# Half of each third expert matrix in whole precision, the gate by one activation function, expert loads in 8 KB pieces

## The chip, the cores and the metric

The kernel runs on one core of a Trainium2 chip. The metric is the device time of one execution in microseconds (us), and of several runs the median.

## The reference, cut to what matters

One layer: a mixer (recurrence and attention), then an MoE feed-forward part with 64 experts over 1,024 tokens, 8 experts a token, all in float32. The change touches only the routed experts. Rows are sorted by expert and cut into blocks of 128; each block is gathered, put through its expert and added back:

```python
def body(acc, blk):
    tok, wt, e = blk
    xb = x_pad[tok]
    hb = jax.nn.silu(xb @ w1_e[e]) * (xb @ w3_e[e])
    yb = (hb @ w2_e[e]) * wt[:, None].astype(xb.dtype)
    return acc.at[tok].add(yb.astype(acc.dtype)), None
```

Here xb is 128x1024, w1_e[e] and w3_e[e] are 1024x256 and w2_e[e] is 256x1024.

## The kernel before, in words

The program has one instruction stream for each engine, written by hand, with semaphores between them. The mixer takes the first half of the time, then the router and the shared expert follow, and from about 1,454 us on the routed experts, one block of 128 rows after another. Their number is known only at run time; the loops `Fori(0, np_)` take two blocks a turn, and each instruction stream reads its expert's buffer number and load counts from a table in SBUF (`expert_raw` L511 on, a load of a register from `tbrow`).

A product in `split` (L764) takes three matmuls of rounded halves: each operand is cut into an exact part in the short format (h) and what is left (l), and h*h, h*l and l*h are summed. So each expert weight has to be cut too: ScalarE copies it to h (`up_exact` L1388, `down_exact` L1400), and then whole minus h is written as l. VectorE does that for the first and second matrix in four chunks of 128x1024 a block (`up_rest` L1882) and for half of the third (`down_rest` L1890); GpSimd does the other half of the third (`down_rest` L730).

For a block g, TensorE does in this order, in one turn of its loop (L1106 to L1112): `turn_block(g-1)`, two transposes of the hidden rows; `block_up(g)`, 8 x 3 matmuls of 512 columns; `turn_rows(g+1)`, eight 128x128 transposes of the gathered rows `xg`; `block_down(g-1)`, 2 halves x 2 x 3 matmuls of 512 columns. In `turn_rows` and `turn_block` the data are the stationary operand and the identity is the moving one.

VectorE's order in a turn (L1918 to L1927): `hidden_rest(g-1)`, `down_rest(g-1)`, two chunks of `up_rest(g+1)`, `hidden_block(g)` (two multiplies: sigmoid by gate row, and that by the other product), `rows_rest(g+1)` (what is left of the turned rows, two of 128x512), and the last two chunks of `up_rest(g+1)`. ScalarE's order is in `tail` (L1432): the gate's sigmoid, the exact part of the turned rows, weight chunk 3, the exact hidden rows, two halves of the third matrix, weight chunk 0, the scaling of the output before, weight chunks 1 and 2. GpSimd gathers rows (`gather` L715), does its `down_rest` and adds outputs in memory (`add` L721).

SyncE issues the loads of weights, in order (L606 to L609): `next_up` waits until the last chunk of an expert's first two matrices is cut, then loads 2 x 1 MB for the expert two further on; `next_down` waits until its third matrix is cut, then loads 1 MB. Each buffer (`W13`, `W2`) holds two experts. Partition p receives rows p, 128+p, ... of the first two matrices, so each piece in memory is one row of 256 floats, 1 KB; of the third matrix a piece is 4 KB.

```python
                sp.dma_start(W13[:, b, :, 0:FE], a["w1_e"][0, ds(e, 1)].rearrange("o (k p) f -> p (o k) f", p=P))\
```

## Time and profile before

| What | us |
|---|---|
| median of 3 runs | 2618.25 (2611.18 to 2619.2) |
| profiled execution, its own time | 2607.63 |
| its span | 2606.0 |
| TensorE busy (PE) | 2311.8 (89%) |
| VectorE busy (DVE) | 1658.7 (64%) |
| ScalarE busy (ACT) | 1409.4 (54%) |
| GpSimd busy (POOL) | 824.6 (32%) |

The profiled execution is one run, taken by the hardware profiler; its span is from the first to the last instruction. Shares are over the whole span, while the change lies in its last 1,150 us. PE rows are matmuls, PEld rows the loads of the stationary operand; a matmul's duration overlaps the next one, so that the distance between two starts counts and not the sum of durations. The letter q behind an engine's name (SPq) is its instruction queue. Line numbers are those of the kernel before.

### The profile page before, as it was taken

To read this page: it belongs to the slowest core of one execution; us is meant where nothing else is said; L and a number is where in the kernel's file an instruction comes from. 1 tells how busy PE (TensorE), PEld (TensorE's weight loads), DVE (VectorE), ACT (ScalarE), POOL (GpSimd) and SP (SyncE) were. 2 spreads that over 40 slices of the span, in tenths; PEclk is the share of its full clock that TensorE was granted. 3 is DMA by queue.
4 is the path that set the end of the run, shared out by engine and by line. 5 is a ranking of instruction groups with operands and counts; after the bars stand their busy time and mean duration, and the time that the engine had idled before them with its cause. 6 is when DMAs were issued, how large, how long until landed. Compare 5 with 4: busy or idle time off the path is not lost.

```text
span 2606.0 us, 41235 instructions
## 1 busy us (share of the span) xinstructions
PE 2311.8 (89%) x10796; PEld 1794.8 (69%) x10796; DVE 1658.7 (64%) x2228; ACT 1409.4 (54%) x2076; POOL 824.6 (32%) x661
## 2 busy tenths in 40 slices
PE   4999999999999989989779488899999998988992
PEld 3777888987777768844644376777777777776771
DVE  6567212025455441542381488899999989988995
ACT  5168211136666551003301377788888878877883
POOL 1000000000000001000107365666676666666662
PEclk7999999999999999999679799999999999999996
DMA  6111123101011016650303389969799799899985
GB/s 245 55 47 43 50 73 112 34 25 41 33 41 57 33 54 263 224 190 10 114 8 115 100 274 359 348 157 289 211 280 332 210 295 310 269 298 327 286 263 176
DMA packets 292142, 433.31 MB, mean 166 GB/s; under 512 B 12931, under 2 KB 232348, under 8 KB 291773
## 3 DMA queue, kind: packets, MB, share of 16 engines
q1 hardware_dynamic: 247628, 268.90, 29.7%
q0 software_dynamic: 44224, 163.27, 22.6%
q8 instruction: 50, 0.82, 0.1%
q14 instruction: 32, 0.25, 0.0%
q10 hardware_dynamic: 208, 0.07, 0.0%
HBM read 353.35 MB, written 79.37 MB: 166 GB/s over the span
## 4 chain that ended last, share of the span: by engine, by line
PE 56%; DVE 11%; issue 10%; DMA 9%; ACTq 5%; ACT 4%; POOL 3%; DVEq 2%; SPq 0%; POOLq 0%
PE PS L767 14%; PE PS L769 13%; PE PS L768 13%; DMA W<-in_w_e_dram 7%; PE PS L974 4%; DVE W13l L1732 4%; PE PS L878 3%; PE PS L928 2%; POOL slot_table_dram L712 2%; ACTq L517 2%; ACTq L513 2%; ACT W13h L1396 2%; PE PS L906 1%; PE PS L829 1%; PE PS L1014 1%
## 5 line engine op out<-in xcount | busy, mean ns | idle before, releaser
L1732 DVE TENSOR_TENSOR W13l<-W,W13h 128x1024 fp32r<-128x1024 f32 x408 | 560.3, 1411 | 64.7 <-ACT W13h L1396 64.4
L1396 ACT ACTIVATE W13h<-W 128x1024 fp32r x408 | 418.5, 1051 | 48.2 <-DMA W<-in_w_e_dram 37.1
L767 PE MATMUL PS<-W13h,xTh 128*128 128x512 f32 x808 | 326.4, 404 | 85.2 <-DVE xTl L1732 84.9
L734 POOL TENSOR_TENSOR W2l<-W,W2h 128x1024 fp32r<-128x1024 f32 x101 | 281.3, 2785 | 135.9 <-ACT W2h L1405 133.3
L767 PE MATMUL PS<-hH,Wh 128*128 128x512 f32 x768 | 317.2, 413 | 6.4 <-DVE hL L1533 6.1
L769 PE MATMUL PS<-W13h,xTl 128*128 128x512 f32 x808 | 318.3, 394 | 0.0
L768 PE MATMUL PS<-W13l,xTh 128*128 128x512 f32 x808 | 317.7, 393 | 0.0
L769 PE MATMUL PS<-hH,Wl 128*128 128x512 f32 x768 | 301.2, 392 | 0.0
L768 PE MATMUL PS<-hL,Wh 128*128 128x512 f32 x768 | 300.6, 391 | 0.0
L767 PEld LDWEIGHTS PS<-W13h,xTh 128*128 128x128 f32 x808 | 153.4, 190 | 134.6 <-issue 105.6
L1732 DVE TENSOR_TENSOR W2l<-W,W2h 128x1024 fp32r<-128x1024 f32 x101 | 237.7, 2354 | 0.5 <-issue 0.2
L1507 DVE TENSOR_TENSOR Wl<-Wraw,Wh 128x1024 fp32r<-128x1024 f32 x64 | 78.2, 1223 | 241.7 <-ACT Wh L1143 241.3
L727 POOL DMA_INDIRECT moe_sum_dram<-yo,sidx x101 | 178.0, 1762 | 116.5 <-POOL sidx L724 60.9
L1405 ACT ACTIVATE W2h<-W 128x1024 fp32r x202 | 203.0, 1053 | 9.4
L767 PEld LDWEIGHTS PS<-hH,Wh 128*128 128x128 f32 x768 | 144.6, 188 | 65.9 <-issue 31.0
L767 PE MATMUL PS<-W2h,hTh 128*128 128x512 f32 x404 | 169.2, 419 | 21.4 <-ACT yo L1425 12.9
L769 PEld LDWEIGHTS PS<-W13h,xTl 128*128 128x128 f32 x808 | 153.3, 190 | 33.6
L768 PEld LDWEIGHTS PS<-W13l,xTh 128*128 128x128 f32 x808 | 153.7, 190 | 29.2
L658 POOL DMA_DIRECT2D heads_hi_dram<-oTh x8 | 4.3, 533 | 515.6 <-ACT oTh L1284 515.6
L769 PEld LDWEIGHTS PS<-hH,Wl 128*128 128x128 f32 x768 | 144.7, 188 | 31.6
L768 PEld LDWEIGHTS PS<-hL,Wh 128*128 128x128 f32 x768 | 145.1, 189 | 27.2 <-issue 1.9
L769 PE MATMUL PS<-W2h,hTl 128*128 128x512 f32 x404 | 160.9, 398 | 0.0
(302 smaller groups left out, 4523.7 us busy)
## 6 DMA issues: line engine op xcount, KB each, us to landing
W<-in_w_e_dram SPq DMA_DIRECT2D x192, 1024.0 KB, 10.3
Wraw<-in_w_in_dram SPq DMA_DIRECT2D x56, 512.0 KB, 3.7
AW<-in_w_ada_dram POOLq DMA_DIRECT2D x12, 2048.0 KB, 13.5
XS<-in_x_dram SPq DMA_DIRECT2D x4, 1024.0 KB, 8.2
Wraw<-in_w_proj_rnn_dram SPq DMA_DIRECT2D x8, 512.0 KB, 3.7
gated_dram<-gateT POOLq DMA_DIRECT2D x8, 512.0 KB, 3.6
heads_hi_dram<-oTh POOLq DMA_DIRECT2D x8, 512.0 KB, 2.9
heads_lo_dram<-oTl POOLq DMA_DIRECT2D x8, 512.0 KB, 3.5
```

What stands on the lines that cost most here:

```text
L513: return eng.value_load(tbrow[0:1, ds(4 * g, 1)], min_val=0, max_val=1)
L727: pool.indirect_dma_start(acc, bass.IndirectOffsetOnAxis(sidx[:, b:b + 1], 0), yo[:, b, :], None, compute_op=ALU.add).then_inc(ro["st"], 16)
L734: pool.tensor_tensor(W2l[1][:, :], W2[:, ds(par, 1), 1, :].rearrange("p o n -> p (o n)"), W2h[:, 1, :].bitcast(fp32), ALU.subtract).then_i ...
L767: pe.matmul(dst, lh, rh, start=first, stop=False)
L768: pe.matmul(dst, lh, rl, start=False, stop=False)
L769: return pe.matmul(dst, ll, rh, start=False, stop=last)
L878: last = pe.matmul(pair(c)[:, n0:n1], QK[h % 2][c * HD:(c + 1) * HD, 0, qt * P:(qt + 1) * P], QK[h % 2][c * HD:(c + 1) * HD, 1, n0:n1], st ...
L974: last = pe.matmul(PS[:, 2 * p + half, :], MG[:, k, t * P:(t + 1) * P], W[:, :, k, :], start=(k == 0), stop=(k == KT - 1))
L1396: act.activation(W13h[:, b, 2 * c:2 * c + 2, :], W13[:, ds(par, 1), 2 * c:2 * c + 2, :].rearrange("p o k n -> p (o k) n"), ACT.Copy)\
L1405: act.activation(W2h[:, f, :], W2[:, ds(par, 1), f, :].rearrange("p o n -> p (o n)"), ACT.Copy)\
L1507: dve.tensor_tensor(Wl[:, r % 2, :, :], Wraw[:, t % 4, :, :], Wh[:, r % 2, :, :].bitcast(fp32), ALU.subtract).then_inc(s_lo, 1)
L1732: dve.tensor_tensor(out_, whole, exact.bitcast(fp32), ALU.subtract).then_inc(s, 1)
```

## The change

1. The first two matrices of an expert are loaded so that partition p receives rows 8p to 8p+7, one piece of 8 KB. The buffers W13, W13h and W13l get another order of axes, and the sum over the 1,024 rows of the matrix now takes rows 8p+k together for each k. So `turn_rows` reads every eighth column of `xg`: 128 floats that lie 32 bytes apart.
2. Of the third matrix only rows 0 to 127 are cut in two. The other half is multiplied whole: one float32 matmul a half of the output, with moving operand W2 and stationary operand hTf, a whole copy of the hidden rows. GpSimd's `down_rest` goes, and one of ScalarE's two copies. TensorE now reads the raw buffer, so it needs the buffer number (a register load in `block_down`), and `next_down` waits for its products (`ro["dn"]`) instead of for GpSimd.
3. The gate is one Silu on ScalarE instead of Sigmoid and a multiply on VectorE.

```diff
@@ -108,18 +108,19 @@
-        W13 = at("W13", 32, [P, 2, KT, 2 * FE])
-        W13h = at("W13h", 0, [P, 2, KT, 2 * FE], f32r)
-        W13l = at("W13l", 112, [P, 2, KT, 2 * FE], f32r)
+        W13 = at("W13", 32, [P, 2, 2, KT, FE])
+        W13h = at("W13h", 0, [P, 2, 2, KT, FE], f32r)
+        W13l = at("W13l", 112, [P, 2, 2, KT, FE], f32r)
         W2 = at("W2", 96, [P, 2, FT, D])
-        W2h = at("W2h", TMP, [P, FT, D], f32r)
-        W2l = [at("W2l0", TMP + 8, [P, D], f32r), at("W2l1", TMP + 44, [P, D], f32r)]
+        W2h = at("W2h", TMP, [P, D], f32r)
+        W2l = at("W2l", TMP + 8, [P, D], f32r)
         xTh = at("xTh", TMP + 24, [P, KT, P], f32r)
...
         hbr = at("hbr", TMP + 41, [P, FE])
-        hTh = at("hTh", TMP + 42, [P, FT, P], f32r)
-        hTl = at("hTl", TMP + 43, [P, FT, P], f32r)
+        hTh = at("hTh", TMP + 42, [P, P], f32r)
+        hTf = at("hTf", TMP + 42 + .5, [P, P])
+        hTl = at("hTl", TMP + 43, [P, P], f32r)
         W2s = at("W2s", 112, [P, FT, D])
@@ -563,9 +563,9 @@
             def expert_up(e, b):
-                sp.dma_start(W13[:, b, :, 0:FE], a["w1_e"][0, ds(e, 1)].rearrange("o (k p) f -> p (o k) f", p=P))\
+                sp.dma_start(W13[:, b, 0, :, :], a["w1_e"][0, ds(e, 1)].rearrange("o (p k) f -> p (o k) f", p=P))\
                     .then_inc(s_up_loaded[b], 16)
-                sp.dma_start(W13[:, b, :, FE:2 * FE], a["w3_e"][0, ds(e, 1)].rearrange("o (k p) f -> p (o k) f", p=P))\
+                sp.dma_start(W13[:, b, 1, :, :], a["w3_e"][0, ds(e, 1)].rearrange("o (p k) f -> p (o k) f", p=P))\
                     .then_inc(s_up_loaded[b], 16)
@@ -599,7 +599,7 @@
                 hold(sp, s_w2l, last)
-                hold(sp, s_w2lp, last)
+                hold(sp, ro["dn"], last + 1)
                 expert_down(e + 2, b)
@@ -727,13 +727,6 @@
-            def down_rest(g):
-
-                par = expert_raw(pool, g)
-                hold(pool, s_w2h, 2 * g + 2)
-                pool.tensor_tensor(W2l[1][:, :], W2[:, ds(par, 1), 1, :].rearrange("p o n -> p (o n)"),
-                                   W2h[:, 1, :].bitcast(fp32), ALU.subtract).then_inc(s_w2lp, 1)
-
@@ -747,7 +740,6 @@
             gather(3, 1)
-            down_rest(0)
             lq.start, lq.n = 4, 0
@@ -755,7 +747,6 @@
                     gather(g + 3, j)
-                    down_rest(g)
                     add(g - 1, j, (2 * i + j) * 16 + 32)
@@ -1069,7 +1060,7 @@
                 for k in range(KT):
-                    last = pe.transpose(PS[:, k // 4, (k % 4) * P:(k % 4 + 1) * P], xg[:, b, k * P:(k + 1) * P],
+                    last = pe.transpose(PS[:, k // 4, (k % 4) * P:(k % 4 + 1) * P], xg[:, b, 0:D].rearrange("t (p k) -> t k p", k=KT)[:, k, :],
                                         ident[:, :])
@@ -1084,20 +1075,20 @@
                         hold(pe, s_wl, 4 * g + k // 2 + 1)
-                    last = split(PS[:, 2 + b, :], xTh[:, k, :], xTl[:, k, :], W13h[:, b, k, :], W13l[:, b, k, :],
+                    last = split(PS[:, 2 + b, :], xTh[:, k, :], xTl[:, k, :], W13h[:, b, :, k, :], W13l[:, b, :, k, :],
                                  k == 0, k == KT - 1)
...
             def block_down(g):
+                par = expert_raw(pe, g)
                 hold(pe, s_hl, g + 1)
                 hold(pe, s_w2l, g + 1)
-                hold(pe, s_w2lp, g + 1)
                 hold(pe, ro["ya"], g + 1)
                 for half in range(2):
-                    n0 = half * HALF
-                    for f in range(FT):
-                        last = split(PS[:, 4 + half, :], hTh[:, f, :], hTl[:, f, :], W2h[:, f, n0:n0 + HALF],
-                                     W2l[f][:, n0:n0 + HALF], f == 0, f == FT - 1)
+                    n = slice(half * HALF, (half + 1) * HALF)
+                    split(PS[:, 4 + half, :], hTh[:, :], hTl[:, :], W2h[:, n], W2l[:, n], True, False)
+                    last = pe.matmul(PS[:, 4 + half, :], hTf[:, :],
+                                     W2[:, ds(par, 1), 1, n].rearrange("p o n -> p (o n)"), start=False, stop=True)
                 last.then_inc(ro["dn"], 1)
@@ -1393,17 +1384,16 @@
                 for c in cs:
-                    act.activation(W13h[:, b, 2 * c:2 * c + 2, :],
-                                   W13[:, ds(par, 1), 2 * c:2 * c + 2, :].rearrange("p o k n -> p (o k) n"), ACT.Copy)\
+                    act.activation(W13h[:, b, :, 2 * c:2 * c + 2, :],
+                                   W13[:, ds(par, 1), :, 2 * c:2 * c + 2, :].rearrange("p o w k n -> p (o w) k n"), ACT.Copy)\
                         .then_inc(s_wh, 1)
...
                 hold(act, ro["dn"], g + 1)
-                for f in range(FT):
-                    act.activation(W2h[:, f, :], W2[:, ds(par, 1), f, :].rearrange("p o n -> p (o n)"), ACT.Copy)\
-                        .then_inc(s_w2h, 1)
+                act.activation(W2h[:, :], W2[:, ds(par, 1), 0, :].rearrange("p o n -> p (o n)"), ACT.Copy)\
+                    .then_inc(s_w2h, 1)
@@ -1413,11 +1403,12 @@
                 hold(act, ro["up"], g + 1)
-                act.activation(sgr[:, :], PS[:, 2 + b, 0:FE], ACT.Sigmoid).then_inc(ro["sg"], 1)
+                act.activation(sgr[:, :], PS[:, 2 + b, 0:FE], ACT.Silu).then_inc(ro["sg"], 1)
...
                 hold(act, ro["hT"], g + 1)
-                act.activation(hTh[:, :, :].rearrange("p f n -> p (f n)"), PS[:, 6, 0:FE], ACT.Copy).then_inc(s_hh, 1)
+                act.activation(hTf[:, :], PS[:, 6, P:2 * P], ACT.Copy).then_inc(s_hh, 1)
+                act.activation(hTh[:, :], PS[:, 6, 0:P], ACT.Copy).then_inc(s_hh, 1)
@@ -1884,13 +1875,13 @@
                     k = slice(2 * c, 2 * c + 2)
-                    rest(W13l[:, b, k, :], W13[:, ds(par, 1), k, :].rearrange("p o k n -> p (o k) n"), W13h[:, b, k, :],
+                    rest(W13l[:, b, :, k, :], W13[:, ds(par, 1), :, k, :].rearrange("p o w k n -> p (o w) k n"), W13h[:, b, :, k, :],
                          s_wl)
...
-                hold(dve, s_w2h, 2 * g + 1)
-                rest(W2l[0][:, :], W2[:, ds(par, 1), 0, :].rearrange("p o n -> p (o n)"), W2h[:, 0, :], s_w2l)
+                hold(dve, s_w2h, g + 1)
+                rest(W2l[:, :], W2[:, ds(par, 1), 0, :].rearrange("p o n -> p (o n)"), W2h[:, :], s_w2l)
@@ -1901,14 +1892,11 @@
                 hold(dve, ro["sg"], g + 1)
-                dve.tensor_tensor(sgr[:, :], sgr[:, :], PS[:, 2 + b, 0:FE], ALU.mult).then_inc(ro["t"], 1)
-                hold(dve, ro["t"], g + 1)
                 dve.tensor_tensor(hbr[:, :], sgr[:, :], PS[:, 2 + b, FE:2 * FE], ALU.mult).then_inc(ro["hb"], 1)
...
             def hidden_rest(g):
-                hold(dve, s_hh, g + 1)
-                rest(hTl[:, :, :].rearrange("p f n -> p (f n)"), PS[:, 6, 0:FE],
-                     hTh[:, :, :].rearrange("p f n -> p (f n)"), s_hl)
+                hold(dve, s_hh, 2 * g + 2)
+                rest(hTl[:, :], PS[:, 6, 0:P], hTh[:, :], s_hl)
...
             rows_rest(0)
```

The order on TensorE (PE) around the end of `turn_rows` and the start of `block_down`, before (W2l_101 and W2l_102 are the two buffers of what is left, W2h the exact part):

```order
L769 MATMUL PS<-W13h,xTl 128x512
L1072 MATMUL PS<-ident,xg 128x128 [waits s_xg1]
L1072 MATMUL PS<-ident,xg 128x128 x7
L767 MATMUL PS<-W2h,hTh 128x512 [waits s_hl,s_w2l,s_w2lp,s_ro_ya]
L768 MATMUL PS<-W2l_101,hTh 128x512
L769 MATMUL PS<-W2h,hTl 128x512
L767 MATMUL PS<-W2h,hTh 128x512
L768 MATMUL PS<-W2l_102,hTh 128x512
L769 MATMUL PS<-W2h,hTl 128x512
```

The same place in the change (W_99 is the raw third matrix, TENSOR_LOAD the load of a register):

```order
L760 MATMUL PS<-W13h,xTl 128x512
L1063 MATMUL PS<-ident,xg 128x128 [waits s_xg1]
L1063 MATMUL PS<-ident,xg 128x128 x7
L513 ISA
L513 TENSOR_LOAD tbrow
L513 ISA x2
L758 MATMUL PS<-W2h,hTh 128x512 [waits s_hl,s_w2l,s_ro_ya]
L759 MATMUL PS<-W2l,hTh 128x512
L760 MATMUL PS<-W2h,hTl 128x512
L1090 ISA
L1090 MATMUL PS<-W_99,hTf 128x512
```

Between the transposes and the first matmul of `block_down` stands a register load with its three helpers; one wait of four is gone, and the second group of three has become one matmul on whole operands.

The order on SyncE (SP) in the loop over experts, before (W_96 is the buffer of the first two matrices, W_99 that of the third):

```order
L566 ISA [waits s_wl]
L566 DMA W_96<-in_w_e_dram 128x8x256
L568 DMA W_96<-in_w_e_dram 128x8x256
L593 ISA
L593 TENSOR_LOAD pendi
L593 ISA x2
L572 ISA [waits s_w2l,s_w2lp]
L572 DMA W_99<-in_w_e_dram 128x2x1024
```

And in the change:

```order
L566 ISA [waits s_wl]
L566 DMA W_96<-in_w_e_dram 128x2048
L568 DMA W_96<-in_w_e_dram 128x2048
L593 ISA
L593 TENSOR_LOAD pendi
L593 ISA x2
L503 REGISTER_ALU [waits s_w2l]
L572 ISA [waits s_ro_dn]
L572 DMA W_99<-in_w_e_dram 128x2x1024
```

The loads stand in the same order; the third matrix's load now waits for TensorE's `block_down`, and the next expert's `next_up` is queued behind it.

## Rows read from the trace of the kernel before

**Rows 1.** The page: busy time over the span; ScalarE's copy: busy us, mean ns.
```profile
PE 2311.8 (89%) x10796; PEld 1794.8 (69%) x10796; DVE 1658.7 (64%) x2228; ACT 1409.4 (54%) x2076; POOL 824.6 (32%) x661
...
L1405 ACT ACTIVATE W2h<-W 128x1024 fp32r x202 | 203.0, 1053 | 9.4
```
**Rows 2.** Two stretches: length; busy time PE, PEld, DVE, ACT, POOL; clock; DMA share; GB/s.
```profile
1800.00:1900.00 100.00, 92.81 (x450) 75.76 (x449) 98.21 (x97) 84.04 (x107) 66.32 (x48) 1.00 0.82 239
...
2300.00:2400.00 100.00, 86.85 (x410) 70.01 (x409) 85.26 (x92) 76.05 (x99) 61.40 (x45) 0.98 1.02 332
```
**Rows 3.** The gate's line: count; ns min/median/max; first and last start.
```profile
L1416 ACT ACTIVATE sgr<-PS x101: 367/384/387, 1470.9 to 2547.8; 128x256 f32<-128x256 f32 x101
```
**Rows 4.** VectorE in order of time, one block: start us, us, what.
```profile
1806.62 1.28 DVE L1732 TENSOR_TENSOR xTl<-PS,xTh 128x512 fp32r<-128x512 f32 x2
...
1810.44 0.42 DVE L1732 TENSOR_TENSOR hTl<-PS,hTh 128x256 fp32r<-128x256 f32 x1 [0.28 <-issue]
1810.79 3.11 DVE L1732 TENSOR_TENSOR W2l<-W,W2h 128x1024 fp32r<-128x1024 f32 x1
1813.82 2.37 DVE L1732 TENSOR_TENSOR W13l<-W,W13h 128x1024 fp32r<-128x1024 f32 x2
1816.11 0.41 DVE L1904 TENSOR_TENSOR sgr<-sgr,PS 128x256 f32<-128x256 f32 x1
...
1817.00 1.28 DVE L1732 TENSOR_TENSOR xTl<-PS,xTh 128x512 fp32r<-128x512 f32 x2
1818.20 2.35 DVE L1732 TENSOR_TENSOR W13l<-W,W13h 128x1024 fp32r<-128x1024 f32 x2
```
**Rows 5.** W2l over the run: count, ns min/median/max.
```profile
L1732 DVE TENSOR_TENSOR W2l<-W,W2h x101: 1212/3086/3480, 1480.7 to 2554.6; 128x1024 fp32r<-128x1024 f32 x101
```
**Rows 6.** TensorE's starts in two blocks; in brackets idle time and its releaser.
```profile
1548.02 0.47 PE L767 MATMUL PS<-W13h,xTh 128*128 128x512 f32 x1 [0.57 <-DVE xTl L1732]
...
1553.59 1.03 PE L1072 MATMUL PS<-ident,xg 128*128 128x128 f32 x8
...
1557.22 0.38 PE L1079 MATMUL PS<-ident,hbr 128*128 128x128 f32 x2
```
**Rows 7.** The same view some 260 us later.
```profile
1813.84 1.03 PE L1072 MATMUL PS<-ident,xg 128*128 128x128 f32 x8
1814.63 0.48 PE L767 MATMUL PS<-W2h,hTh 128*128 128x512 f32 x1
...
1818.68 0.47 PE L767 MATMUL PS<-W13h,xTh 128*128 128x512 f32 x1 [0.83 <-DVE xTl L1732]
```
**Rows 8.** Stationary loads of the shared expert's products, whole float32, 64 matmuls.
```profile
L1025 PEld LDWEIGHTS PS<-WT,hT x128: 190/190/337, 1301.4 to 1424.3; 128*128 128x128 f32 x128
...
1387.18 0.19 PEld L1025 LDWEIGHTS PS<-WT,hT 128*128 128x128 f32 x1 [0.24 <-issue]
1387.61 0.19 PEld L1025 LDWEIGHTS PS<-WT,hT 128*128 128x128 f32 x1 [0.24 <-issue]
```
**Rows 9.** VectorE reductions over 512 elements: 256 bytes apart, and side by side.
```profile
L1811 DVE TENSOR_REDUCE M<-oh x8: 999/1000/1010, 1323.3 to 1329.8; 128x64 f32<-128x512 f32 x8
...
L1835 DVE TENSOR_REDUCE nbk<-oh x1: 686/686/686, 1351.1 to 1351.1; 128x64 f32<-128x512 f32 x1
```
**Rows 10.** Waits on TensorE's queue, 1813 to 1814.5 us; register loads of ScalarE.
```profile
L504 PEldq EVENT_SEMAPHORE  x3: 51/51/51, 1813.9 to 1814.2; - x3
...
L513 ACTq FUSED_REGOPS  x454: 60/152/162, 1453.0 to 2545.2; - x152
...
L513 ACTq TENSOR_LOAD <-tbrow x304: 279/283/1389, 1452.7 to 2544.9; - x152
```
**Rows 11.** SyncE's queue: packets, MB, share; 1368 to 1376, then 1254 to 1259 us.
```profile
q1 hardware_dynamic: 2856, 2.88, 108.0%
...
q1 hardware_dynamic: 499, 1.42, 75.9%
```
**Rows 12.** Who waited for the loads of L568: us in total, times.
```profile
  ACT W13h L1396: 37.1, 17
```

More of the change, by code:

```diff
@@ L348, in layer @@
         sh = {n: sem("s_sh_" + n) for n in ("up", "sg", "t", "hb", "hT", "he", "dn", "ya", "yd")}
-        ro = {n: sem("s_ro_" + n) for n in ("up", "sg", "t", "hb", "hT", "dn", "ya", "st")}
+        ro = {n: sem("s_ro_" + n) for n in ("up", "sg", "hb", "hT", "dn", "ya", "st")}
         s_shared_stored = [sem("s_shst0"), sem("s_shst1")]
@@ L367, in layer @@
         s_w2l = sem("s_w2l")
-        s_w2lp = sem("s_w2lp")
         s_hh = sem("s_hh")
```

## The prediction

> **What bounds the kernel now.** The change touches the routed experts alone, so shares over the whole span [rows 1] say little; I read two stretches inside that part first [rows 2]. From 1800 to 1900 us VectorE is busy 98%, TensorE 93%, ScalarE 84%, and the DMA engines 0.82. From 2300 to 2400 us the DMA share is 1.02 and VectorE falls to 85%: here experts follow that fill one block, so each block needs 3 MB of new weights. The clock is granted in full in both (1.00 and 0.98).
>
> The gate runs once a block: 101 executions from 1470.9 to 2547.8 us [rows 3], 1077 us for 100 steps, so 10.77 us a block on the mean. VectorE in order of time gives an undisturbed block [rows 4]: from xTl at 1806.62 to the next at 1817.00 are 10.38 us with one pause of 0.28. 100 such steps are 1038 us; the other 39 us agree with the 37.1 us in 17 waits of ScalarE for the second weight load [rows 12]. So two things set the end: VectorE in most blocks, the loads in runs of one-block experts. TensorE waits 0.83 us for VectorE before each block [rows 7].
>
> What does VectorE's time consist of? Two subtractions of 128x1024 (W13l) take 2.35 us where nothing disturbs them [rows 4]; W2l, one of the same size, takes 3.09 us in the median, because GpSimd subtracts the other half at the same time, and the quickest W2l took 1.21 us [rows 5].
>
> **The change part by part.**
>
> *VectorE.* Without GpSimd's half, W2l goes from 3.03 us (1810.79 to 1813.82) to about 1.15: -1.9. Gate and product take 0.89 us (1816.11 to 1817.00) [rows 4]; one multiply stays, about 0.35: -0.55. hTl halves: -0.1. From 10.38 to about 7.8 us a block.
>
> *ScalarE.* One copy of 1.05 us goes [rows 1]; the hidden rows are copied in two pieces, which adds less than the 0.38 us of a 256-wide operation [rows 3]. 84.04 us in 100 [rows 2] is 8.7 us a block and becomes 8.0. Silu needs its table once, ahead of the loop. I cost it at nothing, under 2 us in all: the wait for the first weights covers most of it. Whether Silu takes longer than Sigmoid's 384 ns [rows 3] no row shows; both VectorE and ScalarE have over 2 us to spare now.
>
> *TensorE* is late next, and its own time is the sum to make. Now: from the first matmul of `block_up` (1548.02) to the transposes (1553.59) 5.57 us for 24 matmuls, 0.23 each; to `turn_block` (1557.22) 3.63; two transposes and the way to the next block 0.14 [rows 6]. **9.34 us.**
> - Whole-precision half: a float32 product of 512 columns is two records (128 for 64) 0.43 us apart [rows 8], 0.86 us. It replaces three matmuls of 0.23, 0.68 us. Twice a block: **+0.34**.
> - Transposes of every eighth column: eight take 0.79 us now (1813.84 to 1814.63) [rows 7], and each step of 0.11 is the load of the stationary operand, which is what becomes strided. No row has such a load with 32 bytes between words. The nearest is VectorE's reduction of 512 elements: 686 ns side by side, about 1000 ns at 256 bytes [rows 9], 0.61 ns more an element. By that 128 elements cost 0.08 more; if the rate of reads is what is left (686 ns less some 150 of fixed cost is 1.05 ns an element, so 1.66 ns), 128 elements take 0.21 us instead of 0.11. Bounds: 0 (TensorE reads another way), and +0.10 on seven of eight, the first being hidden behind a matmul. 
> - The register load: its parts are 0.15, 0.28, 0.15 and gaps, some 0.75 us [rows 10], and one wait of about 0.15 goes. TensorE's queue executes the three waits from 1813.9 to 1814.2 us [rows 10], only just after the transposes begin (1813.84) and 0.4 us before the first matmul of `block_down` (1814.63) [rows 7]. So 0.75 less 0.15 would delay the queue past its cover by 0.2 to 0.4 us, if the transposes stayed short. With the longer ones there is 0.74 us more cover: **0**. Cover gone: +0.4, and the whole 0.75 at worst. The Trainium skill ("TensorE: Matmul & The Clock Gate", the table's row on queue depth) gives that queue 64 entries. By that the load would be hidden in either case; the row above shows it ahead by no more than the eight transposes, 16 records.
>
> Sum: 9.34 + 0.34 + 0.74 = **10.42 us** a block on TensorE, against 10.38 on VectorE now. VectorE's gain of 2.5 us is not seen: the bound moves to TensorE.
>
> *The loads.* In pieces of 1 KB the queue took 108.0% of 8 us for 2.88 MB, 3.00 us a MB; in pieces of 4 KB 75.9% of 5 us for 1.42 MB, 2.67 us [rows 11]. For 8 KB pieces I take the latter; bounds are no gain and twice that gain. Two loads of 1.05 MB: -0.70 us an expert. Of the blocks, 101 on 64 experts, at least 27 experts have one block. There an expert's loads are on the path, and there alone the gain counts. Against it stands the new wait on SyncE: the third matrix's load now comes after `block_down`, shortly ahead of the next `next_up`, which is queued behind it, so up to one load of 1 MB (2.8 us) passes first. But VectorE frees the buffer about 1 us earlier. Of the 39 us of waits I leave about 12.
>
> Stage: 100 x 10.42 + 12 = 1054 us against 1077: **-23 us**. The profiled execution took 2607.63 us and would take 2585. The median of the runs shown is 10.6 us above it; on the median, 2618.25 - 23, about 2595, and I say 2594.
>
> **The rivals.**
> 1. *Forecast*, 0.48: TensorE bound at 10.3 to 10.55 us. 2580 to 2609 us.
> 2. *The strided transposes cost nothing*, 0.27. TensorE 9.68 us, plus up to 0.4 of the register load, now exposed: 10.08 us. 27 blocks held at some 10.7 by the loads add 17: 1008 + 17 = 1025, -52 us, **2566**; with the register load hidden too, 2552 and less. For it: 0.11 us a transpose is slow for 128 columns, so its limit may not be the memory. Against it: rows 9.
> 3. *The 8 KB pieces give nothing*, 0.13: the third matrix's load ahead of the next two eats the gain, the 39 us of waits stay. 1042 + 39 = 1081, +4 us, **2622**. For it: SyncE's order. Against: a load takes 0.35 us less, and the slack of VectorE.
> 4. *The register load stops TensorE*, 0.12, the slower side. Place: between `turn_rows` and `block_down`. If the queue only starts it when the transposes are done, all of 0.75 us stands on the path: 11.17 us a block, the loads then hidden, 1117 against 1077, +40 us, **2658**. It decides from 10.85 us a block on. For it: single loads of a register took up to 1389 ns [rows 10]. Against: the waits at 1813.9 were executed while transposes ran.
>
> **How the numbers follow.** The predicted time is that of rival 1. About 0.3% (8 us) is what a measurement of this kernel can tell from no change. Faster by more: cases 1 and 2, 0.75. Within: 0.13. Slower: 0.12. The range takes in case 2 down to 2550 us, cases 1 and 3 whole, and of case 4 the part in which half of the load shows, up to 2638.
>
> **What would show it.** In the profile after: GpSimd's subtraction gone and W2l at 1.2 us; VectorE at some 75% in the undisturbed stretch and waiting for ScalarE's hh or weights; TensorE's idle time before `block_up` gone; eight transposes 1.5 us apart from first to next matmul; whole products 0.86 us; first weight loads under 9 us a pair where they run alone. The gate's first to last start 1054 us. It is wrong if the transposes still take 0.8 us (case 2), if waits for the loads stay near 37 us (case 3), or if TensorE stands idle between the last transpose and the first matmul of `block_down` for over 0.3 us (case 4).

## The result and the profile after

The change takes 2542.33 us in the median of 4 runs (2540.73 to 2549.36), and the kernel before, on the same chip, 2617.47 (2611.18 to 2619.2). The ratio is 0.972, with an interval of 0.970 to 0.975: 75 us faster. That is outside the range that was given, 8 us below its lower end.

The profiled execution took 2540.73 us with a span of 2539.1, 66.9 less than before. The medians are 8 us further apart because the profiled execution of before was 10 us quicker than its median, and that of the change 2 us. The sums below go by the two profiles. All of the 66.9 us lies in the routed experts. The gate's line (columns as in [rows 3]) says so:

```profile
L1406 ACT ACTIVATE sgr<-PS x101: 384/384/388, 1473.1 to 2482.6; 128x256 f32<-128x256 f32 x101
```

That is 1009.5 us for 100 steps, against 1076.9 [rows 3]: 67.4 us less, 10.10 us a block in place of 10.77. Silu takes the same 384 ns as Sigmoid, and the trace has one table load for it, 1.28 us at 1471.8.

Three stretches (columns as in [rows 2]; the first lies in a run of one-block experts):

```profile
1560.00:1650.00 90.00, 82.45 (x360) 61.56 (x360) 63.10 (x72) 61.15 (x89) 30.43 (x32) 0.98 1.02 366
1800.00:1900.00 100.00, 100.00 (x458) 76.72 (x457) 80.24 (x94) 79.25 (x115) 43.57 (x42) 1.00 0.84 257
2300.00:2400.00 100.00, 95.41 (x426) 71.65 (x426) 76.41 (x88) 76.28 (x110) 38.84 (x40) 1.00 0.95 321
```

From 1800 to 1900 us TensorE is busy all the time, at full clock (1.00), and VectorE 80% where it was 98% [rows 2]. The bound has moved, as forecast. TensorE in order of time, same columns as [rows 7], through one block:

```profile
1799.85 1.04 PE L1063 MATMUL PS<-ident,xg 128*128 128x128 f32 x8
1800.64 0.48 PE L758 MATMUL PS<-W2h,hTh 128*128 128x512 f32 x1
1800.96 0.39 PE L759 MATMUL PS<-W2l,hTh 128*128 128x512 f32 x1
1801.19 0.40 PE L760 MATMUL PS<-W2h,hTl 128*128 128x512 f32 x1
1801.43 1.02 PE L1090 MATMUL PS<-W,hTf 128*128 x2
1801.89 0.80 PE L758 MATMUL PS<-W2h,hTh 128*128 128x512 f32 x1
...
1803.85 0.38 PE L1070 MATMUL PS<-ident,hbr 128*128 128x128 f32 x2
1803.98 0.48 PE L758 MATMUL PS<-W13h,xTh 128*128 128x512 f32 x1
...
1809.55 1.04 PE L1063 MATMUL PS<-ident,xg 128*128 128x128 f32 x8
```

The eight transposes, now with 32 bytes between the words, take 1799.85 to 1800.64, 0.79 us: just what they took side by side [rows 7]. `block_down` follows them without a gap, so the new register load is hidden too. TensorE's queue had executed it long before (count; ns min/median/max; start):

```profile
L513 PEldq TENSOR_LOAD <-tbrow x1: 305/305/305, 1797.7 to 1797.7; - x1
```

That is 2.1 us before the transposes begin and 2.9 us before the first matmul of `block_down`. From one group of transposes to the next are 9.70 us. That is the 9.34 of before, the 0.34 of the whole-precision half, and nothing else.

VectorE through the same block:

```profile
1801.51 0.42 DVE L1895 TENSOR_TENSOR hbr<-sgr,PS 128x256 f32<-128x256 f32 x1 [0.88 <-ACT sgr L1406]
1802.00 1.29 DVE L1723 TENSOR_TENSOR xTl<-PS,xTh 128x512 fp32r<-128x512 f32 x2
1803.20 2.36 DVE L1723 TENSOR_TENSOR W13l<-W,W13h 128x1024 fp32r<-128x1024 f32 x2
1805.48 0.28 DVE L1723 TENSOR_TENSOR hTl<-PS,hTh 128x128 fp32r<-128x128 f32 x1
1806.15 1.23 DVE L1723 TENSOR_TENSOR W2l<-W,W2h 128x1024 fp32r<-128x1024 f32 x1 [0.39 <-ACT W2h L1395]
1807.29 1.22 DVE L1723 TENSOR_TENSOR W13l<-W,W13h 128x1024 fp32r<-128x1024 f32 x1
1809.05 1.23 DVE L1723 TENSOR_TENSOR W13l<-W,W13h 128x1024 fp32r<-128x1024 f32 x1 [0.54 <-ACT W13h L1387]
```

W2l takes 1.23 us where it took 3.03 [rows 4], and there are pauses (in brackets) at three places: this engine now has time. What has not gone are the waits for the first two loads, in the view of waits (total us, times, longest):

```profile
ACT W13h L1387 <- DMA W<-in_w_e_dram: 42.4, 22, 4.0
```

It was 37.1 [rows 12]. The stage is 100 x 9.70 = 970 us plus 39.5. Not all of the 39.5 is for the loads. By the gate's starts, the first three gaps take 36.9 us, 7.8 more than three blocks of 9.70; run e13 below, where no first load is waited for, has 8.7 there. So some 32 us are left for the loads in the rest of the stage. Before, the same three gaps had 6 us over 10.38 each.

### The profile page after: what moved, and what is told of

Its sections match the earlier page's. It is cut to its first block, busy times and chain, and to the rows that moved or that the text cites. A ratio compares the mean times of both kernels' runs of the same rounds, so it can differ in the third digit from the quotient of the medians.

```text
span 2539.1 us, 40290 instructions
## 1 busy us (share of the span) xinstructions
PE 2328.3 (92%) x10594; PEld 1760.5 (69%) x10595; DVE 1442.7 (57%) x2127; ACT 1318.2 (52%) x2077; POOL 514.8 (20%) x559
## 4 chain that ended last, share of the span: by engine, by line
PE 76%; DMA 7%; DVE 6%; issue 4%; POOL 3%; ACT 2%; ACTq 1%; SPq 0%; DVEq 0%; POOLq 0%
PE PS L758 18%; PE PS L760 17%; PE PS L759 17%; PE PS L1090 5%; PE PS L965 4%; DMA W<-in_w_e_dram 4%; PE PS L1063 3%; PE PS L869 3%; PE PS L919 3%; POOL slot_table_dram L712 2%; DMA moe_sum_dram<-yo,sidx 1%; PE PS L897 1%; PE PS L820 1%; PE PS L1005 1%; DMA AW<-in_w_ada_dram 1%
## 5 line engine op out<-in xcount | busy, mean ns | idle before, releaser
L1723 DVE TENSOR_TENSOR W13l<-W,W13h 128x1024 fp32r<-128x1024 f32 x408 | 488.1, 1219 | 90.8 <-ACT W13h L1387 89.8
L1387 ACT ACTIVATE W13h<-W 128x1024 fp32r x408 | 418.9, 1053 | 46.2 <-DMA W<-in_w_e_dram 42.4
L727 POOL DMA_INDIRECT moe_sum_dram<-yo,sidx x101 | 186.8, 1849 | 165.4 <-DMA moe_sum_dram<-yo,sidx 69.7
L1090 PE MATMUL PS<-W,hTf 128*128 x404 | 208.0, 596 | 0.0
L760 PEld LDWEIGHTS PS<-hH,Wl 128*128 128x128 f32 x768 | 145.3, 189 | 31.8
L718 POOL DMA_INDIRECT xg<-h_dram,idxb x104 | 137.1, 1319 | 87.4 <-POOL idxb L717 85.7
L1723 DVE TENSOR_TENSOR xTl<-PS,xTh 128x512 fp32r<-128x512 f32 x204 | 131.3, 686 | 18.4 <-ACT xTh L1401 14.3
L758 PE MATMUL PS<-W2h,hTh 128*128 128x512 f32 x202 | 130.0, 644 | 5.2 <-DVE W2l L1723 3.8
L1723 DVE TENSOR_TENSOR W2l<-W,W2h 128x1024 fp32r<-128x1024 f32 x101 | 123.7, 1225 | 15.9 <-ACT W2h L1395 14.9
L724 POOL COPY sidx<-tokT 128x1 int32 x101 | 54.5, 540 | 353.9 <-ACT yo L1416 353.9
```

The costliest lines, as they stand in the source:

```text
L718: pool.indirect_dma_start(xg[:, b, :], None, h2d, bass.IndirectOffsetOnAxis(idxb[:, b:b + 1], 0))\
L727: pool.indirect_dma_start(acc, bass.IndirectOffsetOnAxis(sidx[:, b:b + 1], 0), yo[:, b, :], None, compute_op=ALU.add).then_inc(ro["st"], 16)
L758: pe.matmul(dst, lh, rh, start=first, stop=False)
L760: return pe.matmul(dst, ll, rh, start=False, stop=last)
L1090: last = pe.matmul(PS[:, 4 + half, :], hTf[:, :], W2[:, ds(par, 1), 1, n].rearrange("p o n -> p (o n)"), start=False, stop=True)
L1387: act.activation(W13h[:, b, :, 2 * c:2 * c + 2, :], W13[:, ds(par, 1), :, 2 * c:2 * c + 2, :].rearrange("p o w k n -> p (o w) k n"), ACT.C ...
```

## The experiments

All times are medians, each with its ratio to the kernel before, timed on the same chip (medians of that kernel between 2615.6 and 2620.7 us). "The stage" is the time from the gate's first to its last start, from the row of each kernel that answers to [rows 3].

### One part alone

**e1_pieces.** The kernel before, with nothing of the change but the first two loads in pieces of 8 KB and the transposes that go with them:

```diff
-                sp.dma_start(W13[:, b, :, 0:FE], a["w1_e"][0, ds(e, 1)].rearrange("o (k p) f -> p (o k) f", p=P))\
+                sp.dma_start(W13[:, b, 0, :, :], a["w1_e"][0, ds(e, 1)].rearrange("o (p k) f -> p (o k) f", p=P))\
...
-  xg[:, b, k * P:(k + 1) * P]
+  xg[:, b, 0:D].rearrange("t (p k) -> t k p", k=KT)[:, k, :]
```

> The kernel before with the 8 KB pieces and the strided transposes alone. Theory A (the strided read costs TensorE nothing; the pieces relieve the loads): eight transposes stay at about 0.8 us, undisturbed blocks stay at 10.4 us on VectorE, ScalarE's waits for weights fall from 37 us by 15 to 30, and the time falls by as much, 2590 to 2602 us. Rival B (the pieces give nothing either): within 8 us of before. Rival C (the strided read costs 0.7 us a block, only somewhere that the trace does not show): up to 30 us slower than A.

Measured: 2589.22 us, ratio 0.988 (0.985 to 0.990), 30 us faster. The view of waits gives 20.3 us for the loads where before had 37.1, and the stretch from 1800 us on is as VectorE-bound as ever:

```profile
1800.00:1900.00 100.00, 92.30 (x442) 75.43 (x441) 97.51 (x99) 83.72 (x106) 68.32 (x49) 1.00 0.78 228
```

**e2_whole_gate.** The other two parts without this one: the change with loads in 1 KB pieces and transposes side by side.

> The change with loads in 1 KB pieces and transposes of contiguous columns, so the whole-precision half and the Silu gate alone. Theory A (TensorE sets the block at 9.7 us, and the loads have less cover at this pace): undisturbed blocks 9.7 us, waits for weights 55 to 75 us instead of the change's 42, so 15 to 30 us slower than the change, 2557 to 2572 us. Rival B (pieces worth nothing): the change's time, 2542 within 6. Rival C (strided transposes cost 0.7 us a block): faster than the change.

Measured: 2589.57 us, ratio 0.989 (0.986 to 0.992), also 30 us faster than before, and 47 us slower than the change. Undisturbed blocks take the change's 9.70 us, but the loads cost far more than in the change. The last row is TensorE's longest wait in all:

```profile
ACT W13h L1387 <- DMA W<-in_w_e_dram: 69.9, 20, 6.3
...
PE PS L758 <- ACT yo L1416: 35.0, 13, 3.9
```

The second row shows how a late load reaches TensorE. In ScalarE's order the scaling of the output (yo) stands behind the copy that waits for the load, and TensorE waits for yo: 35.0 us here, 1.4 in the change.

So either part alone brings 30 us and both together 75. The faster pace of the blocks leaves less time for each load, and where one-block experts follow each other the gain turns into waiting. The 15 gaps from the fourth gate to the nineteenth lie in such a run. Worked out from the gate's starts in each trace they take 11.5 us each before, 12.2 in e2, 10.9 in e1 and 11.0 in the change. There the pieces bring the gain, and the other two parts alone make it 0.7 us a block slower. The 28 gaps that follow, with few new experts, take 10.3, 9.7, 10.3 and 9.7 us: there the engines count and the pieces do not.

**e3_sigmoid.** The change, with the gate as before:

```diff
-                act.activation(sgr[:, :], PS[:, 2 + b, 0:FE], ACT.Silu).then_inc(ro["sg"], 1)
+                act.activation(sgr[:, :], PS[:, 2 + b, 0:FE], ACT.Sigmoid).then_inc(ro["sg"], 1)
...
+                dve.tensor_tensor(sgr[:, :], sgr[:, :], PS[:, 2 + b, 0:FE], ALU.mult).then_inc(ro["t"], 1)
+                hold(dve, ro["t"], g + 1)
```

> The change with the gate computed as before, by Sigmoid and a multiplication by PSUM on VectorE. Theory A (TensorE sets the pace of a block at 9.70 us, VectorE is at 80% and has 1.9 us to spare): the extra 0.45 us of VectorE is hidden, blocks stay at 9.70 us, the median is within 5 us of the change (2538 to 2548). Rival B (the hidden rows' chain gate, product, transposes, copy, rest is on TensorE's path, since `block_down` waits for hTl): 0.45 us a block or a good part of it shows, 2560 to 2590.

Measured: 2561.65 us, ratio 0.979 (0.977 to 0.981), 19 us slower than the change. Theory A falls: VectorE has time to spare on the mean, but a multiplication of 0.42 us in the chain from one product to the next is not free. The size is that of rival B; its place only in part. The 28 gaps with few new experts take 9.81 us for 9.71, 3 us of the stage's 20. The run of one-block experts has 1 us of it, and the last 54 gaps have 15. TensorE's waits in e3, then the second of them in the change:

```profile
PE PS L758 <- DVE xTl L1723: 25.6, 19, 7.9
PE PS L1070 <- DVE hbr L1897: 10.3, 11, 1.5
...
PE PS L1070 <- DVE hbr L1895: 3.6, 7, 0.9
```

The first is 22.6 in the change. So these two waits account for 10 of the 20 us; the other half is not traced to a wait. In the change, the gate by one function is worth 19 of the 75 us.

### What the subtraction on GpSimd had cost

**e4_short_gp.** The kernel before, with GpSimd's subtraction on 8 of 1,024 columns after the first block (the rest of that half of W2l keeps the first block's values, so the product with the third matrix is not the reference's):

```diff
-                pool.tensor_tensor(W2l[1][:, :], W2[:, ds(par, 1), 1, :].rearrange("p o n -> p (o n)"),
-                                   W2h[:, 1, :].bitcast(fp32), ALU.subtract).then_inc(s_w2lp, 1)
+                pool.tensor_tensor(W2l[1][:, 0:n], W2[:, ds(par, 1), 1, 0:n].rearrange("p o n -> p (o n)"),
+                                   W2h[:, 1, 0:n].bitcast(fp32), ALU.subtract).then_inc(s_w2lp, 1)
```

> The kernel before, with GpSimd's subtraction cut from 1024 to 8 columns after the first block (the rest of that half of what is left stays as it was, so that part of the product is left out in value, not in TensorE's work). Theory A (GpSimd's subtraction holds VectorE up, and this alone set the pace of undisturbed blocks): W2l on VectorE at 1.2 us, undisturbed blocks at 9.34 to 9.45 us on TensorE, more waits for the weights in 1 KB pieces (70 to 90 us), 2565 to 2590 us. Rival B (TensorE's whole products and the gate matter, not the contention): above 2605 us.

Measured: 2577.65 us, ratio 0.984 (0.980 to 0.987), within theory A's range. VectorE's own instruction was not touched, and it became as short as in the change (columns as in [rows 5]):

```profile
L1732 DVE TENSOR_TENSOR W2l<-W,W2h x101: 1208/1216/3009, 1482.5 to 2522.2; 128x1024 fp32r<-128x1024 f32 x101
```

1.22 us in the median instead of 3.09 [rows 5]. One of the 101 took 3.0 us, as long as all took before. That GpSimd's subtraction made VectorE's long is shown, not argued any more. The rest of theory A did not come: blocks took 9.83 us in the 28 gaps with few new experts, not 9.34 to 9.45, as TensorE waits 38 times for xTl, and the waits for the loads were 43.9 us, not 70 to 90. The total fell into the range because these two errors have opposite signs.

**e6_all_split.** The change with both halves of the third matrix cut, both by VectorE, and GpSimd idle. TensorE's sum is then 9.34 us, VectorE's larger by a cut:

```diff
+                for f in range(FT):
+                    hold(dve, s_w2h, 2 * g + f + 1)
+                    rest(W2l[f][:, :], W2[:, ds(par, 1), f, :].rearrange("p o n -> p (o n)"), W2h[:, f, :], s_w2l)
```

> The change, but both halves of the third matrix are cut in two again, both by VectorE with GpSimd idle; pieces and Silu gate as in the change. Theory A (TensorE's own work sets the block): TensorE falls back to 9.34 us a block, VectorE rises to about 9.0 and ScalarE to 8.9, blocks of 9.35 to 9.5, waits for weights rise by some 10 us: 15 to 30 us faster than the change, 2512 to 2527 us. Rival D (ScalarE's and VectorE's chain, now without slack, sets the block): 9.7 us or more, no gain, 2540 to 2560 us.

Measured: 2555.45 us, ratio 0.976 (0.972 to 0.979), 13 us slower than the change, as rival D has it. Here is the stretch from 1800 us on, and TensorE's first wait:

```profile
1800.00:1900.00 100.00, 99.56 (x484) 82.10 (x484) 93.64 (x107) 89.29 (x117) 41.98 (x41) 1.00 0.84 255
...
PE PS L756 <- DVE xTl L1720: 44.1, 39, 7.2
```

VectorE at 94% makes TensorE wait 39 times for xTl, 44 us in all (22.6 us, 16 times, in the change). The whole-precision half costs TensorE 0.34 us a block and is still worth having, since VectorE and ScalarE lose a cut and a copy by it, some 1.2 and 1.1 us.

**e10_quarter.** A middle way: only columns 512 to 1023 of the second half of the third matrix in whole precision, the other quarter cut too, in one longer instruction of each engine:

```diff
-                act.activation(W2h[:, :], W2[:, ds(par, 1), 0, :].rearrange("p o n -> p (o n)"), ACT.Copy)\
+                act.activation(W2h[:, :], W2[:, ds(par, 1), :, :].rearrange("p o f n -> p (o f n)")[:, 0:D + HALF], ACT.Copy)\
```

> The change with only a quarter of the third matrix in whole precision (the second 128 rows, columns 512 to 1023), the other quarter cut by ScalarE and VectorE in one longer instruction each. TensorE's block falls by 0.17 to 9.53 us, VectorE's rises from 7.8 to about 8.4 us, ScalarE's from 7.7 to about 8.3. Theory A (TensorE's own time sets the pace as long as the other engines are below some 90% of it): undisturbed blocks take 9.53, blocks that wait for loads are unchanged, some 70 blocks gain 0.17 us: 2527 to 2537, 5 to 15 us below the change. Rival B (the longer cut makes TensorE wait, as where all of the third matrix was cut): blocks at 9.6 to 9.7, 2540 to 2556, no gain.

Measured: 2545.20 us, ratio 0.972 (0.970 to 0.975), the same as the change. The total is rival B's. Of theory A the step in TensorE is there: in the median two gaps together take 19.07 us for 19.40 in the stretch with few new experts. But TensorE waits for xTl 31.8 us, 23 times, and the stage is 3 us longer. VectorE stands at 88.00 and ScalarE at 85.52 in the 100 us from 1800 us on. So at 88% the loss to waits cancels the gain of TensorE, and at 94% (e6) it is larger, for this order of work.

### Words 32 bytes apart

**e5_contiguous.** The change with the transposes side by side again; the weights stay in 8 KB pieces, so transposed rows meet rows of the weights that are not theirs:

```diff
-                    ... xg[:, b, 0:D].rearrange("t (p k) -> t k p", k=KT)[:, k, :],
+                    ... xg[:, b, k * P:(k + 1) * P],
```

> The change with the transposes reading contiguous columns while the weights stay in 8 KB pieces; the transposed rows then meet the wrong weight rows, the amount of work is the same. Theory A (a stride of 32 bytes costs the stationary load nothing): 2542 us within 4, transposes 0.11 us apart as in the change. Rival C (it costs up to the 0.74 us a block of the prediction): up to 70 us faster.

Measured: 2544.27 us, ratio 0.970 (0.967 to 0.973), no difference from the change. The stride costs nothing here, and that settles the term of 0.74 us.

**e8_strides.** Is that so of every operand? The change with groups of 16 instructions ahead of the first block, alike but for the words' distance. L1104 to L1124 are transposes with whole float32 words 1, 2, 4, 8, 16 and 32 apart as stationary operand. L1128 to L1134 are products whose moving operand is 512 cut words (fp32r) 1, 2, 4 and 8 apart. In L1136 to L1140 the stationary operand is 128 cut words 1, 8 and 32 apart.

```diff
+            for _ in range(16):
+                pe.transpose(PS[:, 7, 0:P], raw[:, 0:1024].rearrange("p (c s) -> p s c", s=8)[:, 0, :], ident[:, :])
+            for _ in range(6):
+                pe.matmul(PS[:, 7, :], xTh[:, 0, :], cut[:, 0:HALF], start=True, stop=True)
```

> The change with a row of test matmuls ahead of the first block: 24 to warm up, 16 transposes each with the stationary operand at steps of 1, 2, 4, 8, 16 and 32 floats, 16 matmuls each with a moving operand of 512 columns at steps of 1, 2, 4 and 8 floats, and 16 each with a cut stationary operand at steps of 1, 8 and 32. Theory A (a strided stationary operand costs TensorE nothing): 0.11 us a transpose at every step. For the moving operand, whose rows pass twice as fast, A leaves it open: 0.23 us at every step, or 0.46 and more from a step of 8 on. Rival C (16-byte lines): 0.11 up to 4 floats and 0.2 from 8 floats on.

One run, 2606.24 us, profiled; its total is of no interest. TensorE in order of time (start us, us, what, count):

```profile
1478.49 2.09 PE L1112 MATMUL PS<-ident,W 128*128 128x128 f32 x16
1480.34 1.64 PE L1114 MATMUL PS<-W13h,xTh 128*128 128x512 f32 x6
1481.82 1.95 PE L1116 MATMUL PS<-ident,W 128*128 128x128 f32 x16
1483.52 1.63 PE L1118 MATMUL PS<-W13h,xTh 128*128 128x512 f32 x6
...
1491.37 3.81 PE L1128 MATMUL PS<-W13h,xTh 128*128 128x512 f32 x16
1495.02 7.41 PE L1130 MATMUL PS<-W13h,xTh 128*128 128x512 f32 x16
1502.24 7.56 PE L1132 MATMUL PS<-W13h,xTh 128*128 128x512 f32 x16
1509.62 7.08 PE L1134 MATMUL PS<-W13h,xTh 128*128 128x512 f32 x16
1516.53 1.92 PE L1136 MATMUL PS<-xTh,W13h 128*128 128x128 f32 x16
1518.28 4.00 PE L1138 MATMUL PS<-xTh,W13h 128*128 128x128 f32 x16
1522.11 3.77 PE L1140 MATMUL PS<-xTh,W13h 128*128 128x128 f32 x16
```

A group's time is the start of the next less its own. Sixteen transposes with words 8 apart take 1483.52 - 1481.82 = 1.70 us, 0.11 each; in the whole trace they are 0.10 to 0.12 apart at all six distances. Of the cut words it is not so. As moving operand they take 3.65 us side by side, 0.23 each, and 7.22, 7.38 and 6.91 us at 2, 4 and 8: twice the time from the first step on. As stationary operand, 1.75 us becomes 3.83 and, up to the next instruction, 3.6. The granted clock is 1.00 (2.4 GHz) from the first of these groups up to 1522.6 us, just after the last one starts, and 0.5 (1.2 GHz) from there on. So the last group's mean is not read from full clock, but its first starts are (1522.11, 1522.33, 1522.55): 0.22 us apart. So strided words do cost TensorE double in two of three cases. The case that the change uses is the third.

### What holds the loads back

**e7_small_w2.** The change with each later load of the third matrix cut to 128 of 1,024 columns (the other columns keep older experts' values):

```diff
-                sp.dma_start(W2[:, b, :, :], a["w2_e"][0, ds(e, 1)].rearrange("o (k p) n -> p (o k) n", p=P))\
+                sp.dma_start(W2[:, b, :, 0:n], a["w2_e"][0, ds(e, 1), :, 0:n].rearrange("o (k p) n -> p (o k) n", p=P))\
```

> The change, with the loads of the third matrix in the loop cut to an eighth of its columns (0.13 MB instead of 1; the rest keeps older values). Waits, order and engine work are the same. Theory A (the remaining 42 us of waits are for the amount of data that stands ahead of the next two loads): waits under 12 us, stage 970 to 985 us, 2505 to 2520 us. Rival B (the wait on SyncE for TensorE's products delays the issue, whatever is moved): 2535 to 2545 us.

Measured: 2526.75 us, ratio 0.962 (0.959 to 0.965), 16 us below the change and between the two theories. The waits for the first two loads fall from 42.4 to 13.5 us. So the bytes of the third matrix make them late. The time falls by half as much.

Is it their order instead? In the change the third matrix's load (L572) is issued 2.5 us ahead of the next expert's two:

```profile
1574.55 0.38 SPq L572 DMA_DIRECT2D W<-in_w_e_dram  x1
1577.07 0.34 SPq L566 DMA_DIRECT2D W<-in_w_e_dram  x1
1577.51 0.40 SPq L568 DMA_DIRECT2D W<-in_w_e_dram  x1
```

In e6, which does not wait for TensorE's products there, it follows the two by 2 us (1576.99, 1577.41 and 1579.59 us), and the waits are still 41.9 us. So the new wait on SyncE is not shown to cost anything.

**e9_half_loads** and **e11_late_halves.** To start loads earlier, e9 brings each of the two loads in two halves and issues the first halves as soon as the cuts that read them must be done. Since that made it slower, e11 keeps the four halves and issues all where the change issues its two loads. The loop over halves is in both; what follows the mark is in e9 alone, while e11 has one wait, for `s_wl`, and then all four:

```diff
+                for q in halves:
+                    k = slice(4 * q, 4 * q + 4)
+                    for w, name in enumerate(("w1_e", "w3_e")):
+                        sp.dma_start(W13[:, b, w, k, :], a[name][0, ds(e, 1)].rearrange("o (p k) f -> p (o k) f", p=P)[:, k, :])\
+                            .then_inc(s_up_loaded[b], 16)
...
+                hold(sp, s_xl, 2 * last)
+                expert_up(e + 2, b, (0,))
+                hold(sp, s_wl, 4 * last)
+                expert_up(e + 2, b, (1,))
```

> The change, with each load of an expert's first two matrices in two halves of 4 KB pieces: the first halves are issued as soon as VectorE has cut the first two chunks and the turned rows of the last block, some 3 us earlier, the second halves as before. Theory A (the loads are late because they are issued late): waits fall from 42 to 20 to 35 us, 2522 to 2538 us. Rival B (the DMA engines have no more to give in these runs, or the third matrix's load ahead in the queue holds the halves back too): 2538 to 2550 us.

> The change with each of an expert's first two loads in two halves (4 KB pieces, four DMAs), all four issued where the change issues its two. The kernel that issued the first halves earlier was 31 us slower than the change. Theory A (the four issues and the 4 KB pieces cost it, since SyncE takes 0.4 to 1 us for each issue and the third matrix's load comes later): it stays 20 to 35 us slower, 2562 to 2578. Rival B (the early issue cost it, by taking bandwidth from the transfers that were due first): close to the change, 2540 to 2552.

Measured: e9 2573.82 us, ratio 0.982 (0.979 to 0.984), a miss for both theories; e11 2580.07, ratio 0.985 (0.983 to 0.988), 38 us slower than the change. The halves cost it, rather than the early issue; between e9 and e11 are 6 us, and their intervals overlap. The size was a little over what theory A gave.

**e12_two_pieces.** Two DMAs as in the change, with each partition's 8 KB put down in two places of 4 KB:

```diff
-                sp.dma_start(W13[:, b, 0, :, :], a["w1_e"][0, ds(e, 1)].rearrange("o (p k) f -> p (o k) f", p=P))\
+                sp.dma_start(W13[:, b, :, 0, :, :], a["w1_e"][0, ds(e, 1)].rearrange("o (p h k) f -> p (o h) k f", p=P, h=2))\
```

> The change with its two loads of an expert kept as two DMAs, but each partition's 8 KB put down in two separate pieces of 4 KB. The kernel with four half-sized DMAs in 4 KB pieces was 38 us slower than the change. Theory A (the number of DMAs costs it, the piece size does not): within 8 us of the change, 2534 to 2550. Rival B (4 KB pieces cost it): 2565 to 2590, as with the four DMAs.

Measured: 2569.19 us (2555.01 to 2574.01), ratio 0.981 (0.977 to 0.984), about 27 us slower than the change. Theory A falls: most of e11's loss is the size of the pieces. Some 11 us are left for the number of DMAs, but the two intervals of ratios touch (e11 from 0.983, e12 to 0.984), so that split is not shown. The waits for the loads are 57.7 us. But packets' own rates do not explain it: averaged over the packets of 1700 to 2500 us, 8 KB took 322 ns in the change (407 GB/s on 16 engines) and 4 KB 171 ns in e12 (383 GB/s), 6%, or some 0.3 us for an expert's first two loads. Nor is the run of one-block experts where it is lost: its 15 gaps take 11.1 us for 11.0, and 24 of the stage's 31 us lie in the last 54 gaps.

**e13_thin_rows** and **e14_thin_rows_4k.** The same piece sizes with one competitor taken away: GpSimd's transfers of token rows, an eighth as large. The gathers fetch other, shorter pieces than the rows asked for, and so do the additions, so neither the input of a block nor the output is the reference's:

```diff
-  pool.indirect_dma_start(xg[:, b, :], None, h2d, ...)
+  pool.indirect_dma_start(xg[:, b, 0:n], None, h2d.rearrange("t (q c) -> (t q) c", c=n), ...)
```

> The change with an eighth of each gathered token row loaded and an eighth of each expert output row added (the gathers and the additions take other, smaller pieces, so most of the input stays that of an earlier block and most of the output isn't added). Theory A (what holds the first loads back in the runs of one-block experts is that they share the DMA engines with the row transfers): waits for the loads fall from 42 us to under 12, 2500 to 2518. Rival B (the wait is the latency of load, cut and release over two buffers, and the row transfers have no part in it): waits stay above 30 us, 2532 to 2545.

> The same thinned row transfers in the kernel whose weights arrive in two DMAs of 4 KB pieces, which was 27 us slower than the change. Theory A (4 KB pieces lose against the row transfers' 4 KB pieces, with which they take turns at the DMA engines, and 8 KB pieces do not): without row transfers the two piece sizes come out alike, within 8 us of the run with thinned rows and 8 KB pieces. Rival B (4 KB pieces are slow by themselves, or their landing in two places costs the engines that read them): it stays 18 to 30 us slower than that run.

Measured: e13 (8 KB pieces) 2504.68 us, ratio 0.958 (0.955 to 0.960); e14 (4 KB) 2505.43, ratio 0.958 (0.956 to 0.960). Both come out as their theories A forecast. The 27 us between the piece sizes are gone, and the loads' waits with them. First the gate's line of e13, then the run of one-block experts, whose columns are those of the three stretches above:

```profile
L1406 ACT ACTIVATE sgr<-PS x101: 384/385/388, 1471.8 to 2450.0; 128x256 f32<-128x256 f32 x101
...
1560.00:1650.00 90.00, 90.00 (x408) 68.87 (x407) 72.48 (x84) 70.42 (x103) 38.12 (x37) 1.00 0.91 329
```

TensorE, busy 82.45 of these 90 us in the change, is now busy throughout, the stage is 978.2 us, which is 970 and the 8 or 9 of the first three gaps, and no wait for a weight load is left among its waits (e14: 2.5 us). The median load of 1 MB lands after 6.7 us here, 9.4 in the change (1480 to 2450 us). So the wait is not a fixed latency. It comes from other bytes on the same DMA engines, the rows' (e13) and the third matrix's (e7).

Why the piece size counts beside the rows is less certain.
The median landings from 1480 to 2450 us agree in sign. From 8 KB to 4 KB pieces (the change to e12) the weights go from 9.4 to 9.7 us and the gathered rows from 8.7 to 8.0. Without the rows' bytes the 4 KB loads are not late (5.3 us in e14, 6.7 in e13), so 4 KB pieces are not slow by themselves. But e13 and e14 both stand at TensorE's 9.70 us a block, where a load that is a little slower would not show in the time. Their equal times alone do not prove the sharing.

## Why the prediction was wrong, step by step

- **TensorE becomes the bound**: right. It is busy 100.00 of 100 us at full clock in the undisturbed stretch, and VectorE fell from 98.21 to 80.24 (forecast: some 75%).
- **W2l at 1.2 us**: right, 1.23; e4 shows the cause. The chain of sums for VectorE gave 7.8 us a block, and 80.24% of 9.70 is 7.8.
- **+0.34 for the whole-precision half**: right. The second product has 0.86 us from its start to the next step (1802.99 to 1803.85), for the two records.
- **+0.74 for the strided transposes: the step that failed.** Measured: 0 (rows above, e5, e8). The bounds were 0 and 0.74, and the choice of the upper end rested on VectorE's reduction, as if a read cost the same for every engine. It does not for these transposes (e5); on TensorE itself it depends on the operand (e8). This was case 2, which had a chance of 0.27. The Trainium skill ("SBUF — State Buffer", the note on cachelines) says that float32 words over 16 bytes apart pay for each access. For these transposes the measurement decides against it. For cut words it costs double, but already at 8 bytes, where two words share a line of 16.
- **The register load hidden**: right in its result, and under the harder condition, without the longer transposes as cover. The forecast had 0.2 to 0.4 us exposed in that case; `block_down` starts right behind the transposes. What was misread is how far the queue runs ahead: the forecast took it as no more than the eight transposes, and the load ran 2.1 us before they began. The Trainium skill ("TensorE: Matmul & The Clock Gate", the table's row on queue depth) gives the queue 64 entries. The trace agrees with that: the load ran 2.9 us before the matmul behind it, and the transposes' 16 records are 0.79 us of this.
- **12 us of waits for the loads: wrong in size.** They were 42.4 us by the view of waits, and some 32 us of the stage. The forecast's own terms do not give 12 either: 27 experts at 0.70 us take 19 off 39, which leaves 20, and no row has a price for the other 8. The gain from the pieces was real: at equal pace it is 17 us of waits (e1, 20.3 for 37.1), and at the new pace 47 us of time (e2). But the faster blocks used it up. The forecast priced a load by its bytes, with the queue to itself, where e13 shows that the wait is gone when the rows' bytes are.
- **The sign and the reason of case 3** (the third matrix's load ahead of the next two eats the gain): this load does delay the others (e7), but its place in the order is not what counts (e6). Its sign, waits that stay near 37 us, did show; the pieces were worth 30 us and more all the same.
- **Case 4** (the register load on TensorE's path): did not happen.

Put together: 9.34 + 0.34 = 9.68 us a block, measured 9.70, and 39.5 us beside it (8 of them in the first three gaps) in place of 12 make the stage 1010 us, 67 less. The forecast had 1054. The term of 0.74 alone is 74 us too many, and the other 28 too few. In case 2 with the register load hidden, the forecast said 2552 or less, and the range ended at 2550. That the result is only 8 us outside the range, and not 36, is luck: the two errors have opposite signs.

What stays open: whether four DMAs of half size cost more than two at all (e11 against e12), why the waits that went in e7 (29 us) gave back only 16 us of time, where half of e3's 20 us goes, and whether it is the share of the DMA engines that the piece size buys. It was not tried to give the rows smaller pieces, which would show the sharing from its other side.

## What to carry to other kernels

When a stage is bound by an engine in some blocks and by loads in others, price a change at the pace that it leads to: here two parts were worth 30 us each alone and 75 together, since each took away what hid the other. For an unknown cost look for a row of the same engine and operand before one of another engine, and let the range reach past the case in which it is nothing. Where a weight load shares the DMA engines with another queue, try larger pieces for it: beside the rows, 8 KB in place of 4 KB was worth 27 us here.

## What the runs showed of the hardware that was not expected

- On TensorE, whole float32 words as stationary operand of a transpose cost the same 0.11 us at every distance from 4 to 128 bytes. Cut words (fp32r) cost double from 8 bytes on as moving operand (0.23 to 0.45 us for 512), and double at 32 and 128 bytes as stationary one (0.11 to 0.24 and 0.22 us). All at a granted clock of 1.00, for 128 bytes by the group's first starts alone. One run.
- Two subtractions of 128x1024 at once, on VectorE and GpSimd, took VectorE 3.09 us in the median, where alone it takes 1.22.
- Loads in 4 KB pieces beside rows in 4 KB pieces lost 27 us against 8 KB pieces. With the rows cut to an eighth they lost nothing, in kernels whose loads had time to spare.
